# First layer of a two-block transformer: norm columns transposed ahead of the fourth modulation chunk and into other banks, a third slot for early modulation chunks, and the chunks spread anew over the projection

### What does this kernel compute?

```python
silu_c, silu_cc = silu(c), silu(c_ctx)
for layer in range(2):
    m_lat = split((silu_c @ mod_w[layer] + mod_b[layer]), 6)     # mod_w: 1024 x 6144 per layer
    m_ctx = split((silu_cc @ mod_w[layer] + mod_b[layer]), 6)
    h_lat = rms_norm(x_lat, norm1_g[layer]) * (1 + m_lat[1]) + m_lat[0]
    h_ctx = rms_norm(x_ctx, norm1_g[layer]) * (1 + m_ctx[1]) + m_ctx[0]
    # layer 0, even_mixer: z = h @ w_in, then windowed attention and spatial gating, then @ w_out
    x = x + m[2] * y
    h = rms_norm(x, norm2_g[layer]) * (1 + m[4]) + m[3]
    x = x + m[5] * expert_choice_ffn(h)
```

### Which lines change?

Three of the four early chunks of `mod0` are multiplied; then the transposes of columns 0 to 6 of the norm come, then the fourth chunk, the modulation columns and the transposes of column 7. The four early chunks and the first `modcol0` all use bank 7, and the norm takes banks 0 to 7 in order (before: chunks in banks 0 to 3, `modcol0` in 4, the norm in 5, 6, 7, 0, 1, 2, 3, 4). Slot 4, which before held one chunk of `mod0` at the start and nothing more until the experts' weights, takes chunks 4 and 7 of `mod0` as well. The first load of GpSimd waits for the fourth early chunk and no longer for the second. The later chunks of `mod0` come after pieces 1, 3, 5, 7, 9, 11, 13, 14 instead of 1, 3, 5, 7, 8, 9, 10, 12, and the first two of `mod1` after 18 and 19 instead of 17 and 18.

```diff
-EV_MODS = {**dict(zip((1, 3, 5, 7, 8, 9, 10, 12), ((0, c) for c in range(4, 12)))),
-           **dict(zip((17, 18, 20, 21, 22, 23, 24, 26, 27, 28, 30, 31), ((1, c) for c in range(12))))}
-MODS_SAVED = 14
+EV_MODS = {**dict(zip((1, 3, 5, 7, 9, 11, 13, 14), ((0, c) for c in range(4, 12)))),
+           **dict(zip((18, 19, 20, 21, 22, 23, 24, 26, 27, 28, 30, 31), ((1, c) for c in range(12))))}
+MODS_SAVED = 15
...
-ALL_BANKS, GEMM_BANKS, ATT_BANKS = range(BANKS), range(0, 4), range(4, 8)
+ALL_BANKS, GEMM_BANKS, ATT_BANKS, LAST_BANK = range(BANKS), range(0, 4), range(4, 8), range(7, 8)
...
-            stage("mod0", range(MOD_EARLY))
-            stage("modcol0", [0])
+            stage("mod0", range(MOD_EARLY), LAST_BANK)
+            stage("modcol0", [0], LAST_BANK)
...
-EVZ_SLOTS, MOD_SLOTS = (0, 1), (2, 3)
+EVZ_SLOTS = (0, 1)
+EARLY_SLOTS = (4, 5, 2, 3)
+MOD_SLOTS = (4, 2, 3, 4, 2, 3, 2, 3) + (2, 3) * 6
...
-        put(("mod0", c), (SPARE_SLOTS + MOD_SLOTS)[c])
+        put(("mod0", c), EARLY_SLOTS[c])
     for n in range(2):
         put(("evz", EVZ_ORDER[n]), EVZ_SLOTS[n])
     mods = [(f"mod{layer}", c) for layer, c in EV_MODS.values()]
     for n, key in enumerate(mods):
-        put(key, MOD_SLOTS[n % 2])
+        put(key, MOD_SLOTS[n])
         if n == 5:
             put(("evz", EVZ_ORDER[2]), EVZ_SLOTS[0])
         elif n == 9:
             put(("evz", EVZ_ORDER[3]), EVZ_SLOTS[1])
...
-    return LOADS_OF[n] - 1 + (SLOT_OF[n] in SPARE_SLOTS and LOADS_OF[n] > 1)
+    return LOADS_OF[n] - 1 + (SLOT_OF[n] in SPARE_SLOTS and n >= CHUNK_AT["moe0", 0])
...
-            Banks(pool).filled("mod0", 1)
+            Banks(pool).filled("mod0", MOD_EARLY - 1)
...
-            def norm(name, xn, tiles, ready, count):
+            def norm(name, xn, tiles, ready, count, ks=range(KD)):
 
                 for t in range(tiles):
                     pe.wait_ge(ready, count - tiles + t + 1)
-                    for k in range(KD):
+                    for k in ks:
...
-            for c in range(MOD_EARLY):
+            for c in range(MOD_EARLY - 1):
                 mod_chunk(0, c)
             pe.wait_ge(sem("base_in"), 16)
+            norm("n1_0", xn4, 4, sem("xn"), 4, range(KD - 1))
+            mod_chunk(0, MOD_EARLY - 1)
             b.drained("mod0", MOD_EARLY - 1)
             mod_cols(0, 0)
-            norm("n1_0", xn4, 4, sem("xn"), 4)
+            norm("n1_0", xn4, 4, sem("xn"), 4, [KD - 1])
```

More of the change, by code:

```diff
@@ L241 @@
 TURNS_PER_LAYER = []
-ALL_BANKS, GEMM_BANKS, ATT_BANKS = range(BANKS), range(0, 4), range(4, 8)
+ALL_BANKS, GEMM_BANKS, ATT_BANKS, LAST_BANK = range(BANKS), range(0, 4), range(4, 8), range(7, 8)
 def _tickets():
     turns = [0] * BANKS
-    at = {ALL_BANKS: 0, GEMM_BANKS: 0, ATT_BANKS: 0}
+    at = {ALL_BANKS: 0, GEMM_BANKS: 0, ATT_BANKS: 0, LAST_BANK: 0}
     def stage(name, keys, banks=ALL_BANKS):
```

### What did one profiled run look like?

One profiled execution on the slowest core, in us unless ns is written; L12 is line 12 of the kernel. 1 busy time (PEld: TensorE's weight loads), 2 busy tenths in 40 slices (PEclk: granted clock), 3 DMA queues, 4 the chain that ended last, 5 costly groups with the idle time before them and its releaser, 6 DMA issues.

```text
span 2378.8 us, 37875 instructions
## 1 busy us (share of the span) xinstructions
PE 2016.2 (85%) x16424; PEld 1502.7 (63%) x16424; DVE 1002.1 (42%) x1908; ACT 749.0 (31%) x1338; POOL 7.1 (0%) x16
## 2 busy tenths in 40 slices
PE   4889988979797889766565655999999999998998
PEld 3767764535353566644343443888888878887887
DVE  2255441313131544501010103665666766556776
ACT  3145320000000435300000002656455446554544
POOL 0000000000000000000000000000000000000000
PEclk8999989999999999887787887999999999999999
DMA  8846449999999712299999998333555543345451
GB/s 348 319 178 260 201 197 428 427 426 428 427 427 427 294 71 107 108 427 427 426 426 426 426 426 329 142 142 142 181 195 191 181 173 142 139 167 199 177 192 74
DMA packets 45571, 643.78 MB, mean 271 GB/s; under 512 B 5168, under 2 KB 5440, under 8 KB 6496
## 3 DMA queue, kind: packets, MB, share of 16 engines
q1 hardware_dynamic: 44352, 637.14, 66.4%
q0 software_dynamic: 1056, 4.23, 0.5%
HBM read 640.30 MB, written 1.05 MB: 270 GB/s over the span
## 4 chain that ended last, share of the span: by engine, by line
PE 61%; DMA 32%; DVE 3%; ACT 2%; issue 1%; SPq 0%; DVEq 0%; ACTq 0%; POOLq 0%
PE bank L881 58%; DMA ring<-in_stream 31%; PE bank L889 3%; DMA arena<-in_b_masks 0%; DVE weights_low L2439 0%; DVE tokens_low L2004 0%; ACT arena L1831 0%; ACT ring L1706 0%; DVE arena L2539 0%; DVE ring L2242 0%; ACT arena L1589 0%; ACT weights_high L1543 0%; ACT arena L1575 0%; DVE x L2055 0%; DVE arena L2169 0%
## 5 line engine op out<-in xcount | busy, mean ns | idle before, releaser
L881 PE MATMUL bank<-ring,arena 128*32 128x128 f32 (+4 forms) x7928 | 637.9, 381 | 226.4 <-DMA ring<-in_stream 222.0
L881 PEld LDWEIGHTS bank<-ring,arena 128*32 128x32 f32 (+1 forms) x7928 | 376.4, 135 | 458.8 <-DMA ring<-in_stream 282.9
L2439 DVE TENSOR_TENSOR weights_low<-ring,weights_high 128x1024 fp32r<-128x1024 f32 (+2 forms) x288 | 343.4, 1194 | 274.2 <-ACT weights_high L1543 269.1
L1543 ACT ACTIVATE weights_high<-ring 128x1024 fp32r<-128x1024 f32 (+2 forms) x288 | 297.8, 1035 | 285.5 <-PE bank L881 284.9
L881 PE MATMUL bank<-weights_high,tokens_high_low 128*128 128x512 f32 (+2 forms) x1152 | 359.3, 386 | 12.0 <-DVE tokens_high_low L2451 10.0
L881 PEld LDWEIGHTS bank<-weights_high,tokens_high_low 128*128 128x128 f32 x1152 | 215.4, 190 | 57.2 <-DVE tokens_high_low L2451 10.6
L1543 ACT ACTIVATE arena<-bank 128x256 f32<-128x256 f32 (+6 forms) x254 | 104.4, 435 | 396.3 <-PE bank L889 306.9
L881 PE MATMUL bank<-weights_low,tokens_high_low 128*128 128x512 f32 (+2 forms) x576 | 219.2, 381 | 0.0
L2159 DVE TENSOR_TENSOR arena<-arena,bank 128x256 f32<-128x256 f32 (+1 forms) x64 | 22.7, 354 | 457.3 <-PE bank L881 457.3
L1667 ACT ACTIVATE arena<-bank 128x256 f32<-128x256 f32 (+1 forms) x64 | 21.1, 330 | 588.9 <-PE bank L881 588.9
L2169 DVE TENSOR_TENSOR arena<-bank,arena 32x512 f32<-32x512 f32 (+1 forms) x128 | 70.9, 554 | 265.3 <-PE bank L881 264.0
(11 more groups left out here) (206 smaller groups left out, 2111.9 us busy)
## 6 DMA issues: line engine op xcount, KB each, us to landing
ring<-in_stream SPq DMA_DIRECT2D x302, 2048.0 KB, 22.0
x<-in_x_in SPq DMA_DIRECT2D x1, 2048.0 KB, 10.5
arena<-in_od_pack POOLq DMA_DIRECT2D x1, 1024.0 KB, 12.7
arena<-in_gains POOLq DMA_DIRECT2D x2, 512.0 KB, 5.8
out<-arena SPq DMA_DIRECT2D x1, 1024.0 KB, 4.0
arena<-in_b_masks POOLq DMA_DIRECT2D x1, 896.0 KB, 11.2
arena<-in_ev_pack POOLq DMA_DIRECT2D x1, 582.0 KB, 9.1
ring<-in_ev_pack POOLq DMA_DIRECT2D x1, 512.0 KB, 11.6
```

The lines of the kernel that those rows point to most:

```text
L881: ins = pe.matmul(o, lhsT, rhs, start=start, stop=stop)
L1543: ins = act.activation(o, i, ACT.Copy)
L2439: dve.tensor_tensor(dst, whole, high.bitcast(F32), ALU.subtract).then_inc(sig, 1)
```

### How fast was the old version?

| what | value |
|---|---|
| time, median of 3 runs | 2378.73 us |
| the profiled execution's own time | 2380.57 us |
| its span | 2378.8 us |
| TensorE (PE) busy | 2016.2 us, 85% |
| VectorE (DVE) busy | 1002.1 us, 42% |
| ScalarE (ACT) busy | 749.0 us, 31% |
| DMA | 643.78 MB, mean 271 GB/s |
| chain that ended last | PE 61%, DMA 32%, DVE 3%, ACT 2% |

### Faster or slower?

Faster: a run takes 1.0% less time than it did.

The changed kernel took 2354.45 us, the median of 4 runs (2353.34 to 2355.87), against 2379.39 us before (2377.65 to 2381.08). The ratio is 0.9896 with a 95% interval of 0.9878 to 0.9913: 24.8 us less, between 20.7 and 29.0.

What follows compares the result with a forecast made beforehand. The first 125 us were taken as bound in turn by the stream, the first norm's scaling and TensorE. Start 5, stream 12 and softmax 1.5 make 18.5 us, less 2.5 for waits: 16 us, hence 2362.7 us, between 2357 and 2370.

Steps and rivals of the forecast that it cites:

- the start: Before the first projection: transposes fill a wait, about 3 us; banks out sooner, about 2 to 3 us; 5 us together.
- the stream: Chunk after piece 7 to transposes after piece 11: third slot and wider spacing let chunks land in time, 12 us less.
- a chunk laid under the first softmax: The chunk now after piece 14 fills part of the first softmax's latency, 1 to 2 us, summed as 1.5.
- new waits: 2.5 us taken off for waits appearing elsewhere: chunk 11 soon after its slot is freed, and the first attention units.
- nothing gained or lost after that: After the first 125 us: time saved in that stretch should stay saved, since all that follows hangs on it.
- the 28 transposes moved into the wait for the fourth chunk: At the start: 28 of 36 transposes fill TensorE's 3.33 us wait and 8 remain, about 3 us less.
- The move of two chunks of the second layer from pieces 17 and 18 to 18 and 19: In the attention: the later respreading by one piece should cost nothing.

Runs made afterwards that it cites:

- the start alone: Kernel before with transposes ahead of the fourth early chunk, the early banks and GpSimd's later first load; slots and places as before: 2369.6 us, ratio 0.9971.
- the fifth profile: Changed kernel with two slots for the modulation chunks as before, the new places kept: 2364.95 us, ratio 0.9944.

### Why the forecast went the right way and fell 8 us short

The main cause of the 24.9 us is that TensorE no longer waits for modulation chunks between pieces 8 and 15 of the first projection, nor falls to its lower clock there. With the third slot and the new places but the old start the kernel took 2360.74 us, 17.6 us less than before, and 14.4 of them lie in one stretch: from the chunk after piece 7 to the first softmax reciprocal went from 38.5 to 24.1 us. The start is the second part: with it alone the kernel was 6.9 us faster (4.8 to 9.3).

The forecast's sum was 5 us for the start, 12 for the stream and 1.5 for a chunk laid under the first softmax, less 2.5 for new waits, hence 16, with nothing gained or lost after that. Point by point, between the profiles before and after:

- **The start was put at 5 us and measured 6.6** (first projection matmul at 50.47 and 43.87), 7.3 counted from TensorE's first chunk, and its inner account was wrong. It gave 3 us to the 28 transposes moved into the wait for the fourth chunk. They take 3.3 to 4.3 us in a wait of 1.4 to 3.3, so they can push that chunk back: from the first chunk to the fourth it is 14.60 us with the old order and the later load, and 16.4 in four of the five profiles with the new order. The 1.8 us lost there nearly cancel the 2.1 gained behind the chunk. In the fifth profile, where the third chunk ran at the upper clock, only 0.2 us were lost. With the old order, but the new banks and the later load of GpSimd, the kernel was already 6.7 us faster, and whatever the order adds lies within the 2 us by which each of these times is uncertain. What brought the start its gain instead: the projection's four banks are emptied first (7.96 us from scaling to first matmul became 4.63, 3.3 us); GpSimd's 0.5 MB no longer go ahead of the fourth chunk, a term that the forecast left out (the chunk came 5.87 us after the third before, 4.91 now); and the fourth chunk ran at the upper clock (3.64 us before, 1.96 in that kernel). This last part may be chance, as the old start took 2.59 us for the same chunk in another kernel. On the load, the Trainium skill, "DMA: Bandwidth & Descriptors", section "Issuing engines are not separate DMA queues", says that transfers issued from different engines run on the same 16 DMA engines and interleave. The runs agree: 5.67 and 5.87 us between the two chunks with that load ahead of the fourth, 4.91 without.
- **The stream was put at 12 us and measured 12.4.** From the chunk after piece 7 to the transposes after piece 11 it was 26.09 us before and 9.80 after; of the 16.29, two chunks of 1.95 us were only moved. The two waits were 8.9 us of it, and the slower clock of the two chunks behind them 3.1. The waits were of the kind that the forecast named: a load goes out when its slot is freed, not when the stream has room. With the start alone, and so everything 7 us earlier, the waits stayed 3.88 and 4.76 us long. The slot alone leaves 31.3 us of the 38.5, the new places alone 31.4, both 24.1; each is worth 7 us, neither makes the other needless.
- **The chunk under the softmax was put at 1.5 us and was worth its whole 1.95:** the first softmax began 21.1 us earlier with a chunk still to come, and its reciprocal 21.1 us earlier with that chunk done.
- **One failed step is the 2.5 us taken off for waits elsewhere.** Nearly none came: the chunk wanted after piece 14 waited 0.41 us, and the attention units kept their pace. From the 1st to the 16th and last reciprocal of the attention it was 109.16 us before and 106.66 after.
- **The 2.5 us gained in the attention are not shown to be the change's.** With only the banks and the load changed, and so the old slots and places, the same stretch took 106.28 us, less than in the changed kernel. The move of two chunks of the second layer from pieces 17 and 18 to 18 and 19 was held to be worth nothing, and at the end of the attention it is: with 17 and 18 put back in the changed kernel, the stretch from the 4th to the 8th unit took 28.00 us instead of 27.08, but from the 4th to the 16th 86.78 instead of 87.27.
- **Of these 2.5 us, 1.5 lie between the first and the fourth unit and go with the clock.** In the windows of 20 us the granted clock of TensorE was 0.74 of full speed from 120 to 140 before and 0.91 in the matching 100 to 120 after:

```profile
120.00:140.00 20.00, 15.20 (x101) 11.46 (x104) 11.42 (x43) 8.74 (x26) 2.00 (x4) 0.74 0.30 108
```

```profile
100.00:120.00 20.00, 15.97 (x95) 11.71 (x94) 12.56 (x49) 9.15 (x28) 2.00 (x4) 0.91 0.50 205
```

  The columns are busy time and count for PE, PEld, DVE, ACT and POOL, then the granted clock, the DMA share and GB/s. In single matmuls of the timelines, 128x512 at the lower level (1.2 GHz) and at the upper one (2.4 GHz), before and after:

```profile
130.74 0.63 PE L881 MATMUL bank<-evz_high,tokens_low 128*128 128x512 f32 x1
...
135.37 0.39 PE L881 MATMUL bank<-evz_low,tokens_high 128*128 128x512 f32 x1
```

```profile
107.49 0.63 PE L883 MATMUL bank<-evz_low,tokens_high 128*128 128x512 f32 x1
...
108.72 0.40 PE L883 MATMUL bank<-evz_high,tokens_low 128*128 128x512 f32 x1
```

  Piece 16 began at 125.92 before and ran at the lower level to its end; after, it began at about 104.5 and reached the upper level at 108. The Trainium skill, "TensorE: Matmul & The Clock Gate", section "What's actually happening", says that the array is gated to 1.2 GHz unless it has been busy, and opens to 2.4. The trace agrees: these matmuls start 0.43 us apart at the lower level and 0.23 at the upper one. That this clock explains the 1.5 us is read from the traces, not shown by a run of its own; what speaks for it is that the same code took 20.96 us there in the kernel with the start alone and 19.57 with the banks and the load alone.
- **The other failed step is that what follows would neither gain nor lose: another 3.0 us came after the attention.** The difference is 23.6 us at the end of the first attention's residual, and 26.7 at the last addition of the first layer's experts. The stretch between the two took 498.5 us before and 495.5 after:

```profile
297.30:795.90 498.60, 437.46 (x3083) 241.66 (x3083) 122.70 (x263) 42.84 (x99) 0.00 (x0) 0.98 0.94 400
```

```profile
273.70:769.20 495.50, 431.84 (x3083) 238.83 (x3083) 122.60 (x263) 42.79 (x98) 0.00 (x0) 0.99 0.95 401
```

  This is no scatter between runs. The three profiled kernels that have both the third slot and the new places took 495.48 to 495.53 us, the five that lack one or both 498.42 to 498.74. It also fits the times, as the third slot and the new places together gave 17.6 us where their stretch in the projection gives 14.4. The two rows show the same 3083 matmuls busy for 5.6 us less, at a granted clock of 0.99 instead of 0.98. Why both parts are needed for this stays open. From there to the last addition of the second layer's experts the difference grows by only 0.6 us more, as the last number of these lines shows (1465.1 and 1437.8; the lines give the first and last start of the whole group):

```profile
L2181 DVE TENSOR_TENSOR x<-x,bank x48: 686/687/690, 445.1 to 1465.1; 128x512 f32<-128x512 f32 x48
```

```profile
L2185 DVE TENSOR_TENSOR x<-x,bank x48: 686/686/690, 420.2 to 1437.8; 128x512 f32<-128x512 f32 x48
```

In sum, the profiled pair is 27.2 us apart: 21.1 up to the first reciprocal (6.6 at the start, 12.4 in the stream, 2.0 under the softmax), 2.5 in the attention, 3.0 up to the end of the first layer's experts and 0.6 in the second layer. The medians are 24.9 us apart, because the profiled run before was 1.2 us slower than its median and the one after 1.1 us faster than its own; that is about the size of the 2.5 us in the attention, which no part of the change explains. Where 5, 12, 1.5 and a loss of 2.5 were forecast, the misses are thus the loss that did not come (2.5), the gain behind the attention (3.0), the start (1.6) and some tenths in each other term.

### What carries over to other kernels?

When a stream is served in order and each load waits for a slot, look at the distance between the use that frees a slot and the use that needs its next load: one more slot and wider spacing each lengthen it, and here each was worth 7 us of 14, while starting earlier only moved the waits. Follow the difference to the end of the kernel too, in more than one pair of profiles: 3.0 us of gain lay behind the first attention, where nothing was edited, and 2.5 us that looked like gain were not the change's. A wait that is removed pays twice where the clock falls behind it, so price it with the slow matmuls after it, and don't take off for new waits that no row shows. Before filling a wait with other work, compare its length with the work's: 28 transposes of 3.3 to 4.3 us in a wait of 1.4 to 3.3 us mostly delayed what was waited for, and giving the next stage the banks that are emptied first brought more than they did.

### What did the runs show that was not expected?

A single 0.5 MB load issued from GpSimd ahead of a 2 MB chunk delayed it by 0.8 to 1.0 us (5.67 and 5.87 us between the third and fourth chunk with it, 4.91 without).

The clock of short stretches differs from run to run with the same instructions: with the old start the fourth chunk took 3.64 us in the kernel before and 2.59 in the one with the new slots and places, and from TensorE's first chunk to the scaling it was 23.87 and 22.64 us. The 20.96 and 19.57 us above are such a pair too. The 10 runs of the kernel with the start alone spread from 2365.63 to 2377.97 us, and its profiled execution, the slowest of them, was 7.2 us ahead of the kernel before at the eighth unit of the attention, and still 7.5 us at 1458 us, but only 2.6 us at its end. A single run of such a kernel would have told nothing about a gain of 7 us.
